# Taking a norm by token halves in an eight-core two-block kernel, and swapping the pool's PSUM bank pairs

## What was changed

At norms two and three the last output tile is computed for tokens 0 to 255 (two column blocks) and then for tokens 256 to 511; the first half's statistics stand before the last quarter of the tile. The update, squares, inverse root, and normalised blocks are made half by half, and so is the first tile behind the norm, with the second half's statistics after its second block. Each of these matmuls and vector operations has 256 columns in place of 512. ScalarE now takes the high part of the weights for the second tile behind the norm, in the middle of the normalised blocks, and VectorE the low part after all of them. All eight steps of `pick_x` follow norm three. The group product writes pair 0, then the four `at_ps` banks, then pair 1 (before: pair 1, `at_ps`, pair 0), waits for the gate's read of the pair and no longer for a weight copy, and the pool's output tiles use the other pair than before. `late_sum(0)` moves to behind the second block of the first pool tile.

```diff
+        def out_bank(n):
+            return 1 - n % 2 if n >= N_POOL_OUT else n % 2
+        GRP_OUT = [ps[:, 0, m, :] for m in range(2)] + [at_ps[:, i, :] for i in range(4)] + [ps[:, 1, m, :] for m in range(2)]
+        HALF = (slice(0, TILE_W), slice(TILE_W, T))
+        def last_out(n, h):
+            return [ps[:, out_bank(n), m, 0:TILE_W] if h == 0 else at_ps[:, 1 + m, 0:TILE_W] for m in range(2)]
...
-                if g == 0:
-                    pe.wait_ge(w_hi_done, N_GRP + 2)
+                if g in (0, 3):
+                    pe.wait_ge(gs_ready, 7 if g == 0 else 8)
...
-                    out_ap = (ps[:, 1, m, :], at_ps[:, m, :], at_ps[:, 2 + m, :], ps[:, 0, m, :])[g]
+                    out_ap = GRP_OUT[2 * g + m]
...
+            def stat_of_half(u, n, h):
+                c = HALF[h]
+                if h == 0:
+                    pe.wait_ge(sq_added, 5 * (u - 1))
+                    pe.wait_ge(root_ready, u)
+                nc.tensor.matmul(last_stat(n, h), mean_m[:, :], rs[:, c], start=True, stop=False, skip_group_check=True)
+                for k in (6, 7):
+                    pe.wait_ge(*((sq_ready, 8 * u + k + 1) if h else (sq_half, 2 * (u - 2) + k - 5)))
+                    last = nc.tensor.matmul(last_stat(n, h), mean_m[:, :], sq[:, k % SQ_RING, c], start=False, stop=(k == 7), skip_group_check=True)
...
+            def last_tile(n, u, src_hi, src_lo):
+                split_ready(n)
+                for h in range(2):
+                    for m in range(2):
+                        c = slice(P * m, P * m + P)
+                        for k in range(KB):
+                            three(last_out(n, h)[m], w_hi[:, n % 2, k, c], w_lo[:, n % 2, k, c], src_hi[:, k, HALF[h]], src_lo[:, k, HALF[h]],
+                                  k == 0, k == KB - 1, (tile_done if h and m else half_ready) if k == KB - 1 else None)
+                        if h == 1 and m == 0:
+                            stat_of_half(u, n, 0)
+            def tile_by_halves(u, n, slot, between, m_done):
+                for h in range(2):
+                    for k in range(KB):
+                        pe.wait_ge(*((h_lo_ready, 8 * FILL[u] + k + 1) if h else (lo_half, 8 * (u - 2) + k + 1)))
+                        for m in range(2):
...
+                        if h == 0 and k == 1:
+                            stat_of_half(u, n - 1, 1)
+                            between()
...
 ScalarE, behind the third output tile:
-                inverse_root(u)
+                log_table()
+                norm_by_halves(n0 + 3, u)
...
+                half_square(6, 0)
+                half_square(7, 0)
+                half_square(6, 1)
+                half_root(0)
+                half_hi(0, 0)
+                half_hi(1, 0)
+                half_square(7, 1)
+                for k in range(2, 5):
+                    half_hi(k, 0)
+                half_root(1)
+                for k in range(5, KB):
+                    half_hi(k, 0)
+                done(n)
+                split(n + 2, n % 2)
+                for k in range(KB):
+                    half_hi(k, 1)
...
 VectorE:
-                    if j == 3:
-                        dve.wait_ge(w_landed[n % 2], (n + 2 - n % 2) * 8 + 16)
-                        nc.vector.tensor_copy(w_hi[:, n % 2], w_raw[:, n % 2]).then_inc(w_hi_done, 1)
...
+                add_squares(u, 2)
+                gain(u)
...
+                half_update(6, 0)
+                half_update(7, 0)
+                half_update(6, 1)
+                norm_by_halves(u, lambda: half_update(7, 1))
+                split(n + 2, n % 2)
+            def norm_by_halves(u, last_update):
...
+                dve.wait_ge(rs_half, u - 1)
+                for k in range(2):
+                    scaled(k, 0)
+                low_half(0, 0)
+                last_update()
+                for k in range(2, KB):
+                    scaled(k, 0)
+                    low_half(k - 1, 0)
+                low_half(KB - 1, 0)
+                root_there(u)
+                for k in range(2):
+                    scaled(k, 1)
+                for k in range(2, KB):
+                    scaled(k, 1)
+                    low_half(k - 2, 1)
+                low_half(KB - 2, 1)
+                low_half(KB - 1, 1)
...
-            pick_x(range(PICK_FIRST))
-            root_there(3)
-            norm(3)
-            split(N_SB + 1, (N_SB + 1) % 2)
...
-            pick_x(range(PICK_FIRST, N_CORES))
+            pick_x(range(N_CORES))
```

More of the change, by code:

```diff
@@ L397, in build_program @@
         half_ready = sem("half_ready")
+        x_half, sq_half, stat_half = sem("x_first_half"), sem("sq_first_half"), sem("stat_first_half")
+        root_half, rs_half = sem("root_first_half"), sem("rs_first_half")
+        t_half, hi_half, lo_half = sem("t_first_half"), sem("h_hi_first_half"), sem("h_lo_first_half")
         csil_zeroed, one_col_done = sem("csil_zeroed"), sem("one_col_done")
@@ L485, in set_cols, with last_stat @@
             return t[:, 4 * first:4 * (first + n)].rearrange("p (i h s) -> p s h i", h=2, s=2)
+        def out_bank(n):
[4 more added lines that the diff above has]
+            return [ps[:, out_bank(n), m, 0:TILE_W] if h == 0 else at_ps[:, 1 + m, 0:TILE_W] for m in range(2)]
+        def last_stat(n, h):
+            return at_ps[:, 0, 0:TILE_W] if h == 0 else ps[:, out_bank(n), 0, TILE_W:T]
         def raw_free(engine, n):
@@ L579, in tile @@
                      quarter=None, half_done=None):
+                bank = out_bank(n)
                 if n != 2:
@@ L593, in tile @@
                     inc = (tile_done if m else half_done) if finish and k == ks[-1] else None
-                    three(ps[:, slot, m, :], w_hi[:, slot, k, c], w_lo[:, slot, k, c], src_hi[:, k, :], src_lo[:, k, :],
+                    three(ps[:, bank, m, :], w_hi[:, slot, k, c], w_lo[:, slot, k, c], src_hi[:, k, :], src_lo[:, k, :],
                           first and k == ks[0], last and k == ks[-1], inc)
@@ L601, in h_block @@
                 return lambda k: pe.wait_ge(h_lo_ready, 8 * fill + k + 1)
[L603 to L609, removed]
-                for k in (6, 7):
-                    pe.wait_ge(sq_ready, 8 * u + k + 1)
-                    nc.tensor.matmul(at_ps[:, 0, :], mean_m[:, :], sq[:, k % SQ_RING, :], start=False,
-                                     stop=(k == 7), skip_group_check=True).then_inc(sq_used, 1)
+            def stat_of_half(u, n, h):
[4 more added lines that the diff above has]
+                nc.tensor.matmul(last_stat(n, h), mean_m[:, :], rs[:, c], start=True, stop=False, skip_group_check=True)
+                for k in (6, 7):
+                    pe.wait_ge(*((sq_ready, 8 * u + k + 1) if h else (sq_half, 2 * (u - 2) + k - 5)))
+                    last = nc.tensor.matmul(last_stat(n, h), mean_m[:, :], sq[:, k % SQ_RING, c], start=False, stop=(k == 7), skip_group_check=True)
+                    if h:
+                        last.then_inc(sq_used, 1)
+                if h == 0:
+                    last.then_inc(stat_half, 1)
@@ new lines, in tile_by_halves @@
+            def tile_by_halves(u, n, slot, between, m_done):
[3 more added lines that the diff above has]
+                        for m in range(2):
+                            c = slice(P * m, P * m + P)
+                            three(ps[:, 0, m, HALF[h]], w_hi[:, slot, k, c], w_lo[:, slot, k, c], h_hi[:, k, HALF[h]], h_lo[:, k, HALF[h]],
+                                  k == 0, k == KB - 1, m_done[m] if h and k == KB - 1 else None)
+                        if h == 0 and k == 1:
+                            stat_of_half(u, n - 1, 1)
+                            between()
@@ L657, in late_sum @@
                     pe.wait_ge(y_taken, turned[1])
+                if p == 0:
+                    pe.wait_ge(one_col_done, 2)
                 if g == first:
@@ L681, in mod_turn @@
                 last.then_inc(mod_summed, 1)
-            LATE_AT = {(N_POOL, 0): (late_sum, 0), (N_POOL + 5, 0): (late_sum, 1), (N_POOL + 6, 1): (mod_turn, 7),
+            LATE_AT = {(N_POOL + 5, 0): (late_sum, 1), (N_POOL + 6, 1): (mod_turn, 7),
                        (N_POOL + 7, 3): (late_sum, 2)}
@@ L694, in step @@
                         do, i = LATE_AT[n, count[0]]
-                        if do is late_sum and i == 0:
-                            pe.wait_ge(one_col_done, 2)
                         do(i)
@@ L720, in update_tiles @@
             def update_tiles(n0, fill, u, src_hi=h_hi, src_lo=h_lo, ready=None):
[L722 to L725, removed]
+                for j in range(3):
+                    tile(n0 + j, (n0 + j) % 2, src_hi, src_lo, ready if j == 0 else None, quarter=late_quarters(n0 + j, mod_quarter))
+                last_tile(n0 + 3, u, src_hi, src_lo)
             pe.wait_ge(consts_done, 1)
@@ L818, in _ @@
             update_tiles(N_CONV_OUT, 1, 2, src_hi=g_hi, src_lo=g_lo, ready=h_block(1))
```

(82 more changed lines are left out.)

## What the kernel has to compute

```python
h = _rms(x, norm_g[i]) * (1.0 + sc) + sh          # norm 0 (conv), norm 2 (pool), norm 3 (second block)
...
def _pool_mixer(h, w_in, w_grp, scale, w_out):
    v, g = jnp.split(h @ w_in, 2, axis=-1)
    ...                                            # four window means, minus v
    y = jnp.einsum('blgc,gcd->blgd', pooled, w_grp).reshape(B, L, BRANCH) * scale
    return (y * jax.nn.silu(g)) @ w_out
...
x = x + gt * o
```

## Baseline

| what | value |
|---|---|
| median of 3 runs | 891.72 us |
| profiled execution, its time and its span | 891.09 us, 889.3 us |
| TensorE (PE) busy | 825.2 us, 93% |
| VectorE (DVE), ScalarE (ACT) busy | 473.9 us, 244.1 us |
| PE waits for the low part of h (DVE), in all | 13.8 us, 5 times, longest 4.2 us |
| PE waits for the high part of weights (ACT) | 3.4 us, once |
| PE waits for streamed weights (DMA) | 13.8 us, 20 times |
| granted PE clock in 315.5 to 321, 410 to 430 and 478 to 485 us | 0.69, 0.83, 0.61 of full |

### Its profile

How to read it: one execution, slowest core, us unless ns; L and a number is a source line. 1 busy time by engine, 2 the same in 40 slices (tenths; PEclk the granted TensorE clock), 3 DMA queues, 4 the chain that set the end, 5 groups by cost and what they waited for, 6 DMA issues and landing times.

```text
span 889.3 us, 11079 instructions; the slowest of 8 cores (883.2 to 889.3 us)
## 1 busy us (share of the span) xinstructions
PE 825.2 (93%) x4682; PEld 599.4 (67%) x4682; DVE 473.9 (53%) x639; ACT 244.1 (27%) x355; POOL 43.3 (5%) x87
## 2 busy tenths in 40 slices
PE   4799999999989989998998999999999999989876
PEld 1566665565657768786885878888878876654443
DVE  1449999997966778945769452434243202110001
ACT  4233321311363243422424131332221022011001
POOL 0001010100000100010010000000000000000000
PEclk9899999999999999998998999999999999978886
DMA  9968364544114715485183887774646749999993
GB/s 245 318 203 255 125 215 136 170 142 139 51 48 145 233 48 174 149 266 169 48 262 116 282 286 258 235 250 160 209 143 223 228 152 319 342 348 345 326 342 132
DMA packets 33313, 183.11 MB, mean 206 GB/s; under 512 B 3696, under 2 KB 3952, under 8 KB 18032
## 3 DMA queue, kind: packets, MB, share of 16 engines
q1 hardware_dynamic: 21312, 139.15, 47.6%
q0 software_dynamic: 11520, 41.95, 14.9%
q10 hardware_dynamic: 432, 1.31, 0.4%
HBM read 182.13 MB, written 0.26 MB: 205 GB/s over the span
## 4 chain that ended last, share of the span: by engine, by line
PE 72%; DMA 14%; DVE 8%; ACT 3%; issue 2%; SPq 1%; DVEq 0%; ACTq 0%
PE ps L568 15%; PE ps L570 14%; PE ps L569 14%; DMA w_raw<-w_stream 11%; PE ps L881 10%; PE at_ps L774 5%; PE at_ps L644 3%; DMA y_sb<-mod_stream 2%; PE at_ps L1017 2%; DMA mod_chunk<-mod_stream 1%; DVE y_sb L1637 1%; PE at_ps L952 1%; DVE w_lo L1478 1%; DVE mod_acc L1553 1%; PE at_ps L940 1%
## 5 line engine op out<-in xcount | busy, mean ns | idle before, releaser
L568 PE MATMUL ps<-h_hi,w_hi 128*128 128x512 f32 x512 | 211.3, 413 | 14.6 <-DVE h_lo L1511 13.8
L569 PE MATMUL ps<-h_lo,w_hi 128*128 128x512 f32 x512 | 202.1, 395 | 0.0
L570 PE MATMUL ps<-h_hi,w_lo 128*128 128x512 f32 x512 | 202.1, 395 | 0.0
L568 PEld LDWEIGHTS ps<-h_hi,w_hi 128*128 128x128 f32 x512 | 97.7, 191 | 50.7 <-issue 32.3
L1637 DVE SCALAR_TENSOR_TENSOR y_sb<-ypad,cols,y_sb 128x512 f32<-128x512 f32 x192 | 128.2, 745 | 0.0
L570 PEld LDWEIGHTS ps<-h_hi,w_lo 128*128 128x128 f32 x512 | 97.6, 191 | 21.5
L569 PEld LDWEIGHTS ps<-h_lo,w_hi 128*128 128x128 f32 x512 | 97.9, 191 | 20.3 <-issue 1.9
L881 PE MATMUL ps<-w_raw,h_own 128*64 128x256 f32 x736 | 94.3, 411 | 8.6 <-DMA w_raw<-w_stream 6.5
L881 PEld LDWEIGHTS ps<-w_raw,h_own 128*64 128x64 f32 x736 | 55.2, 146 | 41.5 <-DMA w_raw<-w_stream 8.7
L1478 DVE TENSOR_TENSOR w_lo<-w_raw,w_hi 128x2048 fp32r<-128x2048 f32 x28 | 64.1, 2288 | 28.8 <-ACT w_hi L1113 28.7
L1341 ACT ACTIVATE y_copy<-ps 128x256 f32<-128x256 f32 x35 | 13.4, 384 | 202.5 <-PE ps L881 202.5
(11 more groups left out here) (222 smaller groups left out, 996.2 us busy)
## 6 DMA issues: line engine op xcount, KB each, us to landing
w_raw<-w_stream SPq DMA_DIRECT2D x119, 1024.0 KB, 11.4
mod_chunk<-mod_stream POOLq DMA_DIRECT2D x80, 512.0 KB, 5.9
y_sb<-mod_stream SPq DMA_DIRECT2D x8, 512.0 KB, 17.4
gs_sb<-mod_stream SPq DMA_DIRECT2D x8, 512.0 KB, 15.6
w_raw<-w_stream SPq DMA_DIRECT2D x6, 512.0 KB, 23.4
x_sb<-x_t SPq DMA_DIRECT2D x4, 512.0 KB, 8.6
rope<-rope_in ACTq DMA_DIRECT2D x1, 512.0 KB, 9.5
decay<-decay_in ACTq DMA_DIRECT2D x1, 512.0 KB, 10.3
```

The costliest lines, as they stand in the source:

```text
L568: nc.tensor.matmul(out_ap, a_hi, b_hi, start=start, stop=False, skip_group_check=True)
L569: nc.tensor.matmul(out_ap, a_hi, b_lo, start=False, stop=False, skip_group_check=True)
L570: last = nc.tensor.matmul(out_ap, a_lo, b_hi, start=False, stop=stop, skip_group_check=True)
```

## Forecast, written ahead of the run

The prediction took TensorE to bound all three places the change touches, idle and then slowly clocked at each. Its terms summed as 891.7 - 6.2 - 2.2 + 4.5 = 887.8 us, range 883.0 to 892.3.

## Timing with the edit

The edit hardly moved the run time (-0.31%).

The changed kernel takes 0.9969 of the time of the kernel before (95% interval 0.9959 to 0.9979), measured beside it: 2.8 us less of 891.3 us, about 888.5 us. That is faster by 0.31%. The ratios leave out the runs, 4 of its 14, in which the cores of one die worked at a lower clock and took longer; the median of all 14 is 889.19 us.

The account below looks back on a forecast made before the run.

Parts of the forecast that it names:

- 6.2 us gained in the group product: Pool's group product: group 0 in the free bank pair drops TensorE's 3.36 us wait; gain about 6.2 us.
- 2.2 gained at norm two: Norm two: halves let statistics and first blocks run beside the tile's last quarter; 29.3 us against 31.5, gain 2.2.
- 4.5 lost at norm three: Norm three: late modulation chunk, picks ahead of the bank copy, then idle at a lower clock; loss about 4.5 us.
- 421.1 was forecast: Group product: its stage ends near 421.1, where the output tile behind it began only at 427.29 before.
- the forecast was 29.3 us: Norm two: 29.3 us from the last tile's start to the second tile behind the norm, against 31.5.
- this split: Norm two: the next tile's split now stands behind VectorE's half operations; no size of its own given.
- 0.40 us by estimate: Norm two: VectorE's 32 half operations, estimated 0.40 us each, last 2 us longer than its 16 whole ones.
- two reasons: Norm three: last modulation chunk lands at 468.15, delaying the first half's update; all eight picks precede the bank-freeing copy.
- some 39 us: Norm three: the next wide tile begins some 39 us after the last output tile did, not 36.
- The prediction's strongest way to the other side: Norm three's idle stretches and low clock cost 11 us, norm two gains nothing: about 896 us; chance of slower 0.13.
- The stages behind shift along: Stages behind the changed places: they follow TensorE and shift along; no size of its own given.

## Afterwards

### Why the prediction was right

**The main cause.** Most of the gain comes from the pool's group product, and norm three loses most of the whole gain again. With only the PSUM pairs swapped the kernel took 885.2 us, 0.9928 of the time before, 6.4 us less; with everything but norm three's halves it took 883.6 us, 0.9906, 8.4 us less. Norm three by halves then takes 5.6 of the 8.4 us back, so that 0.9969, 2.8 us, is left. The prediction was 887.8 us, 3.9 less than 891.7, as the sum of three terms: 6.2 us gained in the group product, 2.2 gained at norm two and 4.5 lost at norm three. Each was found with its sign.

**Group product: 6.2 forecast, 6.4 measured.** The product's first group wrote the pair that the last gate tile still held and waited for a weight copy queued behind that gate's read; TensorE stood 3.36 us and then ran its next matmuls at half clock (0.50 over 412 to 418 us, 1.2 GHz). In the other pair it starts at once, the clock stays full, and the pool's first output tile begins at 421.03 instead of 427.29; 421.1 was forecast. On the slowest cores of the two profiles, 3.4 us of this are the stand and 2.7 the clock. VectorE's chain, which starts only 1 us earlier, is far enough ahead.

**Norm two: 2.2 forecast, about 2.0 measured** (0.9928 against 0.9906; in the traces the stretch over norm two is 1.75 us shorter). From the start of the last output tile to that of the second tile behind the norm the forecast was 29.3 us; the trace shows 29.5 (299.23 to 328.77). The stand of 4.22 us for the first block is gone, and two of 0.5 us are left. The weights of the next tile, now split behind the halves, cost 0.67 us of waiting; the prediction had named this split and given it no price of its own. VectorE's half operations, which the forecast put at 0.40 us by estimate, do start every 0.40 us (at norm three: 470.92, 471.31, 471.70) where the whole ones did every 0.66 (479.22, 479.88, 480.54 before): half the columns take 0.6 of the time. The Trainium skill, "VectorE: DVE Perf Modes", section on the TRN2 errata, says that operations read from SBUF pay a fixed extra time per instruction, and advises tiles of 512 elements or more; this trace agrees in kind, with 0.40 against half of 0.66, 0.33.

**Norm three: a loss of 4.5 forecast, 5.6 measured.** The prediction gave two reasons: the picks (VectorE's gathering of the core's own tokens) stand in front of a copy that TensorE needs, and a modulation chunk that VectorE must reduce lands late. Both were found. First, the picks: all eight stood in front of the copy that frees the bank for the second wide tile. TensorE waited 2.9 us for it on every core, where it had not waited before, and on four of the eight then worked at half clock for some microseconds, which cost 1.5 to 2.5 us more. With the copy moved ahead of six picks the kernel took 884.0 us, 0.9906, 5.6 us less than the changed kernel. Second, the late chunk. It cost little before, because the whole tile's last update could not start before the tile ended. On the slowest core of the profile before, where the chunk was late, VectorE began this update (the second of the first row, at 471.42) 0.4 us later than on cores where the chunk was in time, and TensorE stood only for the first normalised block:

```profile
470.76 1.41 DVE L1573 SCALAR_TENSOR_TENSOR x_sb<-ps,mods,x_sb 128x512 f32<-128x512 f32 x2
...
478.12 0.76 PE L568 MATMUL ps<-h_hi,w_hi 128*128 128x512 f32 x1 [3.92 <-DVE h_lo L1511]
```

Over the eight cores the late chunk moved this update by 0 to 0.8 us. By halves the chunk is needed a quarter of a tile earlier, and TensorE stood 1.4 to 3.0 us for it, on three of the eight cores; there the second wide tile began 39.4 to 40.1 us after the third output tile's update, on the other five 36.1 to 36.4. With the chunks moved behind the norm as well, and all eight picks behind the copy, the kernel took 879.8 us, 0.9873. That the time is that of the slowest core makes a late chunk count in full: in both profiles in which it could show, three or four of the cores drew one.

**What was mis-sized.** The prediction reckoned the loss at norm three for one core: a second wide tile that begins some 39 us after the last output tile began, not 36, and a lower clock behind. The slowest core of the profile behaved so (39.4 us, and 1.5 us for the clock). The others did not: the late chunk struck cores 2, 4 and 6, the lower clock at the second wide tile cores 3, 4, 5 and 7, and the loss over the stage from the third output tile to the retention mix is 0.6 us on the best core and 5.4 on the worst (252.1 and 256.9 against 251.5). The worst sets the time. Of the 1.1 us between the sum, 3.9, and the measured 2.8, this term makes up all (5.6 less 4.5); the other two miss by 0.2 each, to opposite sides. But 5.6 is known only to about 1.6 us either way, by estimate from the intervals, so the timing does not show that 4.5 was too small. The prediction's strongest way to the other side, no gain at norm two and 11 us lost at norm three, did not come.

**The stages behind shift along.** This was assumed, and holds to a microsecond or so: from the first copy of the retention part to the start of VectorE's last instruction every kernel tried took 170 to 174 us on each core, with medians of 170.4 to 172.9, though TensorE waits for streamed weights in the last 100 us. The kernel starts each transfer when its slot comes free, so their stretch moves with TensorE.

### What to carry to other kernels

When work is cut finer to overlap a serial stretch, ask of each queue in that stretch what was harmless only because something else was waiting too: a transfer that lands late, an unrelated job that filled an idle slot. Price the parts of a change apart; here a small swap of buffers gained 6.4 us, and cutting norm three in halves gave 5.6 of a possible 8.4 back until two small things were reordered. And read the stages core by core when the slowest core counts, since a median hides a late transfer that hits three cores of eight.

### What was not expected

- The granted clock in the last stretch (774 to 880 us) was 0.98 on the changed kernel's slowest core and 0.80 on that of the kernel before, whose row is

```profile
774.00:880.00 106.00, 88.50 (x602) 50.61 (x598) 7.18 (x21) 11.01 (x31) 0.00 (x0) 0.80 0.95 324
```

  TensorE is busy for 75.4 us there instead of 88.5 and waits longer for weights (25.7 against 13.8 us over the span), and the tail is equally long: the clock bought nothing where streaming (321 and 324 GB/s) is the limit. The lower clock belongs to that execution and not to that kernel: over the whole span its cores read 0.947 to 0.962, and in eight other runs of the same kernel, at 890.3 to 892.6 us, 0.973 to 0.987. What lowered it stays open.
- After a stand of 2.95 us at 465.44 the clock of the changed kernel's core 4 stayed full, while after one of 2.88 us at 493.26 it was at half, 1.2 GHz, over 495 to 498 us. Cores 2 and 6 stood 2.48 and 1.41 us at the place of the first, and theirs was at half for about 3 us behind it. The length of the idle time alone did not decide it; what did stays open.
- Matmuls of 256 columns start every 0.12 us behind weight loads of 0.19 us each, 0.240 for two against 0.23 for one of 512: cutting a tile in halves cost TensorE little. The Trainium skill, "TensorE: Matmul & The Clock Gate", section "Back-to-back issue gap", gives 262 cycles for 256 columns as the gap of isolated matmuls, by estimate 0.109 us at 2.4 GHz; the trace's 0.12 us is somewhat longer, and it decides.
